# Expert weights in a ring of nine, tokens picked and put back by one-hot products, and the down weights' loads issued by ScalarE

## The chip, the core and the metric

The kernel runs on one core of a Trainium2 chip. TensorE (PE) multiplies, VectorE (DVE), ScalarE (ACT) and GpSimd (POOL) do the rest, and SyncE (SP) issues most of the DMAs. The core's 16 DMA engines bring data from HBM to the on-chip memory and back. The metric is the device time of one execution in microseconds; 1 MB is a million bytes here.

## The reference

One inference step of a decoder of two layers: 256 prompt tokens and 64 sample tokens, 320 in all, width 1024, float32 throughout. Layer 0 mixes by attention and retention, layer 1 by a state space model. After each mixer stands a mixture of 32 experts, which this change is about:

```python
eid = g[:, None] * MOE_PER_GROUP + ti            # two experts for each token
hb = xf[toks] @ w13[e]                           # 1024 -> 2 x 512
yb = (jax.nn.silu(hb[:, :D_EXPERT]) * hb[:, D_EXPERT:]) @ w2[e]   # 512 -> 1024
y = jnp.zeros((n_tok, d)).at[buf_tok].add(yb * buf_w[:, None])
```

An expert's `w13` is 4.19 MB and its `w2` 2.10 MB: 6.29 MB for an expert, 201.3 MB for a layer, and every expert of both layers is used. With the reference's inputs an expert gets 9 to 29 of the 640 assignments in layer 0 and 10 to 30 in layer 1. So with slots for 32 tokens, each layer needs exactly 32 blocks of tokens, one for each expert.

## The kernel before

`in_proj_phases` normalizes the input (`norm_phase` with the tag `n10`) and multiplies it by `w_in`, whose blocks of 384 columns go through a ring of four, `win_ring`. Each phase is a block of instructions of the five engines, and all engines wait for each other at the end of a block. Then follow the mixer, `out_proj_phase`, a norm, `routing_phase` (which expert, which slot) and `experts_phase`; layer 1 has the state space model and `glu_phase` ahead of the same norm, routing and expert phases, and a last norm ends the program.

The expert phase before is a loop over blocks of 32 tokens with run-time conditions, three blocks to a round. For a block, POOL copies 32 row numbers and gathers the rows from HBM (`xg`); PE turns them (`xps`), and multiplies them by `w13` into `gu`, eight groups of 128 rows of the weights by four column strips. ACT takes the silu of the gate half, DVE multiplies by the other half (`hid`), PE turns the product (`hps`), DVE copies it (`hidT`), PE multiplies by `w2` into `yps`, and DVE copies the result to `y`. SP issues everything that moves: for block b+3 the two halves of `w13` and then `w2` into the buffers that block b has used, and four stores of `y` to a scratch tensor in HBM, `yblk`. Three blocks of weights have room at a time, nine loads of 2.10 MB; all nine are begun ahead of the expert phase, and the other 87 loads of a layer follow as buffers come free.

After the loop `Combination` (in the norm that follows) gathers each token's two result rows from `yblk`, six indirect DMAs of POOL, and DVE adds them to `h`, weighted. `yblk` is cleared once, at the start of the program, by eight DMAs of POOL.

Of the kernel before, what the change touches and what calls it, by code (L numbers as in the profile page):

```python
# [41 lines left out]
MAXB = NE + (2 * NTOK - NE) // SLOT  # L42

MINB = 2 * NTOK // SLOT
BUFS = 3

NBLK = -(-(MAXB + BUFS) // BUFS) * BUFS
# [93 lines left out]
class Core:  # L141
# [7 lines left out]
    def lasting_semaphores(self, ctx):  # L149

        def sem(name):
            return ctx.enter_context(self.nc.semaphore(name))

        self.cleared = sem("yblk_cleared")
        self.gathered = [[sem(f"gathered{li}{b}") for b in range(BUFS)] for li in range(2)]
        self.combined = [sem(f"yg_got{m}") for m in range(2 * TILES)]
        self.w13_ready = [[sem(f"w13_ready{li}{b}") for b in range(BUFS)] for li in range(2)]
        self.w2_ready = [[sem(f"w2_ready{li}{b}") for b in range(BUFS)] for li in range(2)]

# [39 lines left out]
def norm_phase(k, tag, gain, chunks, store, ahead=None, later=None, behind=None, gain_at=None, combine=None):  # L199
# [9 lines left out]
    with k.phase() as ctx:  # L209
# [11 lines left out]
        added, warm = k.sem(f"added_{tag}"), k.sem(f"warm_{tag}")  # L221
        if first:
            s_h, s_ident = [k.sem(f"h_ready{t}") for t in range(TILES)], k.sem("ident_ready")
        with nc.Block() as block:  # L224
# [18 lines left out]
            if combine:  # L243
                @block.gpsimd
                def _(pool):
                    combine.gather(pool)

            @block.scalar
            def _(act):
# [4 lines left out]
                for t in range(TILES):  # L254
# [3 lines left out]
                    if combine:  # L258
                        act.wait_ge(added, t + 1)
# [12 lines left out]
            def _(dve):  # L272
                nc.vector.memset(ss[:], 1.0).then_inc(cleared, 1)
                o = Own(dve, own)
                if combine:
                    for t in range(TILES):
                        combine.add(o, t)
                        dve.sem_inc(added, 1)  # L278
# [34 lines left out]
def in_proj_phases(k, z, gain, mix, qt, load_later):  # L313
# [7 lines left out]
    NB, RING = 384, 4  # L321
    BLOCKS = IN_W // NB
    w = k.i["w_in_even"].rearrange("e (p c) n -> p (e c) n", c=KC)
    with k.phase() as ctx:
# [3 lines left out]
        wr = sb("win_ring", [P, RING, KC, NB])  # L328
# [7 lines left out]
        w_ready = [k.sem(f"win_ready{r}") for r in range(RING)]  # L336
# [14 lines left out]
        zero = sb("zero_rows", [P, D])  # L351
        zeroed, cleared = k.sem("zero_made"), k.cleared
# [26 lines left out]
        with nc.Block() as block:  # L379
            @block.sync  # L380
            def _(sp):
                for n in range(RING, BLOCKS):
                    sp.wait_ge(done[2], n // 2 - 1)
                    sp.dma_start(wr[:, n % RING], w[:, :, n * NB:(n + 1) * NB]).then_inc(w_ready[n % RING], 16)

            @block.gpsimd
            def _(pool):

                nc.gpsimd.memset(zero[:], 0.0).then_inc(zeroed, 1)
                pool.wait_ge(zeroed, 1)  # L390
                rows = k.d["yblk"].shape[0] - MINB * SLOT
                LOTS = 8
                assert rows % LOTS == 0 and rows // LOTS <= P
                lots = k.d["yblk"][MINB * SLOT:].rearrange("(n p) d -> n p d", n=LOTS)
                for n in range(LOTS):
                    pool.dma_start(lots[n], zero[0:rows // LOTS]).then_inc(cleared, 16)

# [14 lines left out]
                pool.wait_ge(cleared, 16 * LOTS)  # L412

            @block.tensor
            def _(pe):
# [54 lines left out]
                for n in range(BLOCKS):  # L470
                    r = n % RING
                    pe.wait_ge(w_ready[r], 16 * (n // RING) + 16)
# [586 lines left out]
def out_proj_phase(k, mix, behind):  # L1059
# [4 lines left out]
    with k.phase() as ctx:  # L1064
        wo = k.sb(ctx, "wo", [P, KM, D])
# [64 lines left out]
def moe_route(k, ctx, li):  # L1130

    return {
        "slot_tok": k.sb(ctx, f"slot_tok{li}", [SLOT, NBLK], U32),
        "dest": k.sb(ctx, f"dest{li}", [P, TILES, 2], U32),
        "weight": k.sb(ctx, f"weight{li}", [P, TILES, 2]),
        "experts": k.sb(ctx, f"experts{li}", [1, NBLK], I32),
        "total": k.sb(ctx, f"total{li}", [1, 1], I32),
    }


class ExpertWeights:

# [1175 lines left out]
```

## Time and profile before

| what | value |
|---|---|
| three runs, median (lowest to highest) | 1737.28 us (1736.96 to 1739.55) |
| the profiled execution, its own time | 1732.96 us |
| its span, first to last instruction | 1731.1 us |
| PE busy in the span | 68% |
| DVE, ACT, POOL busy | 26%, 14%, 9% |
| moved by DMA, mean rate | 492.79 MB, 285 GB/s |
| read from HBM | 470.29 MB |
| mean granted TensorE clock | 0.794 of full speed |

The profiled execution takes 4.3 us less than the median of the runs, so a sum made against it is to be raised by that much to be compared with timed runs. The span has two stretches, about 408 to 870 us and 1228 to 1691 us, in which the DMA engines are never idle: the two expert phases. Elsewhere PE or DVE work with DMA mostly waiting.

### The profile page before, as it was taken

Reading aid. Unit: us, or ns where it says so; the run is one execution under the profiler, and the core shown is the slowest. Engines: PE = TensorE matmul, PEld = TensorE weight load, DVE = VectorE, ACT = ScalarE, POOL = GpSimd, SP = SyncE. Lnnn points to the kernel's source line nnn. Section 1 sums busy time; section 2 is a strip of 40 time slices with the busy share of each in tenths; the row PEclk is TensorE's granted clock in tenths of the full one; section 3 lists DMA queues with packets and bytes.
Section 4 is the critical chain, followed back from the end, with each engine's and each line's share of the span. In section 5 each row is a group of like instructions: output and inputs, shape, how many; then the busy total and the mean of one; then the engine's idle time right before and its main releaser. Section 6 shows DMA issues by size and latency. Waiting matters only on the chain. (4 is left out here: it accounts for less than half of the span.)

```text
span 1731.1 us, 28355 instructions
## 1 busy us (share of the span) xinstructions
PE 1178.1 (68%) x10943; PEld 703.4 (41%) x10943; DVE 450.5 (26%) x1062; ACT 249.8 (14%) x383; POOL 162.4 (9%) x233
## 2 busy tenths in 40 slices
PE   5999887956766675666735357993676666666661
PEld 3555664343433333333325246533443333333331
DVE  1014554041110001010137997125110100100112
ACT  1010212011101101110114133202110110110011
POOL 1100001001000000000012900000100000000001
PEclk8999879957977777787765569895787877777776
DMA  9322354756999999999952002726699999999994
GB/s 320 122 97 74 126 167 164 316 194 241 397 418 415 412 412 416 412 407 411 427 151 59 1 1 99 270 101 242 255 403 411 413 408 411 415 412 408 413 427 138
DMA packets 88789, 492.79 MB, mean 285 GB/s; under 512 B 20508, under 2 KB 46364, under 8 KB 63484
## 3 DMA queue, kind: packets, MB, share of 16 engines
q1 hardware_dynamic: 80596, 472.56, 68.7%
q0 software_dynamic: 5696, 17.70, 3.1%
q10 hardware_dynamic: 2448, 1.87, 0.5%
q8 instruction: 32, 0.52, 0.1%
q14 instruction: 17, 0.14, 0.0%
HBM read 470.29 MB, written 21.79 MB: 284 GB/s over the span
## 5 line engine op out<-in xcount | busy, mean ns | idle before, releaser
L1537 PE MATMUL gu<-w,xgT_e 128*32 128x256 f32 x3456 | 293.8, 514 | 194.0 <-DMA w<-in_moe_w 188.1
L1537 PEld LDWEIGHTS gu<-w,xgT_e 128*32 128x32 f32 x3456 | 136.7, 146 | 331.2 <-DMA w<-in_moe_w 192.9
L1556 PE MATMUL yps<-w,hidT_e 128*32 128x256 f32 x2048 | 162.5, 473 | 24.6 <-DVE hidT_e L1580 24.6
L1578 DVE TENSOR_TENSOR hid_e<-gu,act_g_e 64x256 f32<-64x256 f32 x64 | 27.4, 428 | 559.0 <-ACT act_g_e L1566 559.0
L1566 ACT ACTIVATE act_g_e<-gu 64x256 f32<-64x256 f32 x64 | 24.0, 375 | 841.2 <-PE gu L1537 841.2
L477 PE MATMUL z_ps<-win_ring,xT 128*128 128x384 f32 x384 | 130.2, 496 | 8.2 <-PEq L224 8.2
L1549 PE MATMUL hps<-ident,hid_e 32*64 32x32 f32 x1024 | 73.2, 279 | 67.6 <-DVE hid_e L1578 67.6
L1549 PEld LDWEIGHTS hps<-ident,hid_e 32*64 32x64 f32 x1024 | 68.0, 209 | 96.5 <-issue 96.5
L1556 PEld LDWEIGHTS yps<-w,hidT_e 128*32 128x32 f32 x2048 | 71.6, 132 | 85.5 <-issue 33.6
L477 PEld LDWEIGHTS z_ps<-win_ring,xT 128*128 128x128 f32 x384 | 73.0, 194 | 58.2 <-issue 12.7
L1566 ACT ACT_TABLE_LOAD x64 | 82.1, 1283 | 39.3 <-issue 18.2
L1514 POOL COPY idx_e<-slot_tok 32x1 uint32 x64 | 11.5, 179 | 787.0 <-PE xps L1531 722.3
L1531 PEld LDWEIGHTS xps<-ident,xg_e 32*128 32x128 f32 x512 | 61.1, 198 | 44.6 <-issue 44.6
L1531 PE MATMUL xps<-ident,xg_e 32*128 32x32 f32 x512 | 68.1, 273 | 12.3 <-DMA xg_e<-scratch_xn,idx_e 12.3
L1583 DVE COPY y_e<-yps 128x256 f32<-128x256 f32 x64 | 27.2, 425 | 177.8 <-PE yps L1556 177.8
L1537 PE MATMUL gu<-wg_first,xgT_e 128*32 128x256 f32 x640 | 48.3, 468 | 21.6 <-DMA wg_first<-in_moe_w 20.4
L1517 POOL DMA_INDIRECT xg_e<-scratch_xn,idx_e x64 | 56.2, 879 | 50.9 <-POOL idx_e L1514 50.9
L1085 PE MATMUL op_acc<-wo,mixT 128*128 128x512 f32 (+1 forms) x144 | 55.1, 606 | 0.5 <-ACT mixT L1116 0.5
L1580 DVE COPY hidT_e<-hps 128x128 f32<-128x128 f32 x64 | 18.7, 292 | 85.0 <-PE hps L1549 85.0
L1537 PEld LDWEIGHTS gu<-wg_first,xgT_e 128*32 128x32 f32 x640 | 23.3, 134 | 42.9 <-DMA wg_first<-in_moe_w 21.3
L1984 PE MATMUL s_ps<-ident,s_fs 128*128 128x128 f32 x64 | 15.1, 384 | 37.0 <-DVEq L1945 37.0
L1576 DVE COPY xgT_e<-xps 128x256 f32<-128x256 f32 x64 | 27.2, 425 | 40.0 <-PE xps L1531 39.9
(362 smaller groups left out, 1231.5 us busy)
## 6 DMA issues: line engine op xcount, KB each, us to landing
w<-in_moe_w SPq DMA_DIRECT2D x172, 2048.0 KB, 36.7
wg_first<-in_moe_w SPq DMA_DIRECT2D x20, 2048.0 KB, 34.4
win_ring<-in_w_in_even SPq DMA_DIRECT2D x12, 1536.0 KB, 10.5
scratch_yblk<-y_e SPq DMA_DIRECT2D x256, 32.0 KB, 32.9
wo<-in_w_out_even SPq DMA_DIRECT2D x4, 1536.0 KB, 11.5
wg_first<-in_s_w_glu SPq DMA_DIRECT2D x2, 2048.0 KB, 10.6
wg_rest<-in_s_w_glu SPq DMA_DIRECT2D x2, 2048.0 KB, 13.6
scratch_yblk<-zero_rows POOLq DMA_DIRECT2D x8, 496.0 KB, 9.0
```

Of the source, the lines that this page charges most:

```text
L477: last = nc.tensor.matmul(zp[:, t, n % 2, 0:NB], k.xT[:, c, P * t:P * (t + 1)], wr[:, r, c, :], start=c == 0, stop=c == KC - 1)
L1085: last = nc.tensor.matmul(out, mixT[:, c, P * t:P * t + ROWS[t]], wo[:, c, half * 512:(half + 1) * 512], start=c == 0, stop=c == KM - 1)
L1517: nc.gpsimd.indirect_dma_start(xg[p][:], None, k.d["xn"], bass.IndirectOffsetOnAxis(ap=idx[p][:], axis=0)).then_inc(gathered[p], 16)
L1531: last = nc.tensor.transpose(xps[:, c, :], xg[p][:, c:D:KC], k.ident[0:SLOT, 0:SLOT])
L1537: last = nc.tensor.matmul(gu[p][STRIP[q], 0:WIDE], xgT[p][:, c, :], wa[p][:, c, WIDE * q:WIDE * (q + 1)], start=c == 0, stop=c == KC - 1)
L1549: last = nc.tensor.matmul(hps[64 * q:64 * q + 64, 0, j * SLOT:(j + 1) * SLOT], hid[strip, j:WIDE:4], k.ident[strip, strip], start=True, st ...
L1556: last = nc.tensor.matmul(yps[p][STRIP[q], 0:WIDE], hidT[:, j, :], wb[p][:, j, WIDE * q:WIDE * (q + 1)], start=j == 0, stop=j == 3)
L1566: nc.scalar.activation(act_g[HI, :], gu[p][0:64, 0:WIDE], ACT.Silu).then_inc(silu, 1)
L1576: nc.vector.tensor_copy(xgT[p][:], xps[:]).then_inc(x_copied, 1)
L1578: nc.vector.tensor_tensor(hid[HI, :], gu[p][HI, 0:WIDE], act_g[HI, :], ALU.mult).then_inc(hidden, 1)
L1580: nc.vector.tensor_copy(hidT[:].rearrange("p j n -> p (j n)"), hps[:, 0, :]).then_inc(h_copied, 1)
L1583: nc.vector.tensor_copy(y[p][:], yps[p][:, 0:WIDE]).then_inc(y_copied, 1)
```

## The change

- **Picking and putting back.** For four experts at a time (a quad; 128 slots) DVE makes one-hot matrices from each token's slot number: `pick` (320 tokens by 128 slots) and `mixw`, the same with the token's weight in place of the one. PE multiplies the normalized rows, which still lie on chip, by `pick` (24 products, `xps`) and so gets the quad's tokens already turned; ACT and DVE copy half each to `xgT`. PE turns `mixw` (`back`, 3 products), and once a quad's results lie together in `y4`, multiplies them by `back` (6 products, `comb`), which DVE adds to `h`. The gather of rows, the stores to `yblk`, the combining gathers, the clearing of `yblk` and the store of the normalized rows go.
- **Ring of nine.** Weights go through nine slots of 2.10 MB in the order gate-up half, gate-up half, down (`WeightRing`). SP loads the two gate-up halves of expert e+3 once expert e has used its half (`first_used`, `gate_up`). ACT loads the down weights of e+3, right behind its two copies of expert e's result from `yps`; DVE copies the other two strips.
- **Written out.** The 32 experts are written out, with no conditions. Blocks beyond 32 tokens of an expert, if any, are done one by one in a loop behind (`more`); here it runs no block.
- **Around it.** The routing phase makes no lists of tokens any more. `k.clear()` (a block in which POOL clears semaphores) stands ahead of each expert layer too. The tables of the first mixer are loaded at the start of the in-projection's block, no longer in the norm's block ahead of it.

```diff
+    def load(self, sp, unit):
+        slot = unit % RING
+        sp.dma_start(self.slots[slot], self.source(unit // UNITS, unit % UNITS)).then_inc(self.k.ring_ready[self.li][slot], 16)
...
         def ahead(sp):
-            for r in range(RING):
+            for r in range(SLOTS_IN):
                 sp.dma_start(wr[:, r], w[:, :, r * NB:(r + 1) * NB]).then_inc(w_ready[r], 16)
-            for t, name in ((rope, "rope"), (xpos, "xpos"), (causal, "causal")):
-                sp.dma_start(t[:], k.c[name]).then_inc(tables, 16)
-            load_later(sp)
...
             @block.sync
             def _(sp):
-                for n in range(RING, BLOCKS):
+                for t, name in ((rope, "rope"), (xpos, "xpos"), (causal, "causal")):
+                    sp.dma_start(t[:], k.c[name]).then_inc(tables, 16)
+                load_later(sp)
+                for n in range(SLOTS_IN, BLOCKS):
...
+                for unit in range(RING, UNITS * NE):
+                    e, what = divmod(unit - RING, UNITS)
+                    if what == 0:
+                        sp.wait_ge(first_used, e + 1)
+                        ring.load(sp, unit)
+                    elif what == 1:
+                        sp.wait_ge(gate_up, e + 1)
+                        ring.load(sp, unit)
...
+                gather(0)
+                for b in range(NE):
...
+                    if i == 2:
+                        turn_back(q)
+                    ring.wait(pe, UNITS * b)
+                    gate_up_products(pe, x, units, gu[b % 2], 0).then_inc(first_used, 1)
+                    ring.wait(pe, UNITS * b + 1)
+                    gate_up_products(pe, x, units, gu[b % 2], 1).then_inc(gate_up, 1)
+                    if i == 0 and q:
+                        combine(q - 1)
+                    if i == 1 and q + 1 < QUADS:
+                        gather(q + 1)
                     pe.wait_ge(hidden, b + 1)
...
+                    hidden_turns().then_inc(h_turned, 1)
                     pe.wait_ge(h_copied, b + 1)
...
+                    ring.wait(pe, UNITS * b + 2)
+                    down_products(units[2]).then_inc(y_done, 1)
+                combine(QUADS - 1)
...
                     act.wait_ge(gate_up, b + 1)
+                    if b:
+                        act.wait_ge(hidden, b)
+                    S.activation(act_g[HI, :], gu[b % 2][0:64, 0:WIDE], ACT.Silu).then_inc(silu, 1)
...
+                    act.wait_ge(y_done, b + 1)
+                    if i == 0 and q >= 2:
+                        act.wait_ge(combed, NO * (q - 1))
+                    S.copy(y4[q % 2][STRIP[i], 2 * WIDE:3 * WIDE], yps[STRIP[2], 0:WIDE])
+                    S.copy(y4[q % 2][STRIP[i], 3 * WIDE:], yps[STRIP[3], 0:WIDE]).then_inc(ycopied_a, 1)
+                    if UNITS * b + 2 + RING < UNITS * NE:
+                        ring.load(act, UNITS * b + 2 + RING)
...
             out_proj_phase(k, mix, wo, early)
+            k.clear()
+            moe_layer(k, 0, routes[0], ring, place, RING - 3)
```

On SP, at the start of the program, the first norm's block ends with the branch at L224. Before, the loads of eleven tables stand ahead of that branch:

```order
L341 DMA win_ring<-in_w_in_even 128x8x384 x4
L343 DMA rope<-table_rope 128x48
L343 DMA xpos<-table_xpos 128x384
L343 DMA causal<-table_causal 128x512
L602 DMA mixer_dmat<-table_dmat 128x1024
L602 DMA mixer_dmat_s<-table_dmat_s 64x512
L602 DMA mixer_dq<-table_dq 128x24
L602 DMA mixer_dk<-table_dk 128x8
L602 DMA mixer_dk_s<-table_dk_s 64x64
L602 DMA mixer_dc<-table_dc 128x8
L602 DMA mixer_own<-table_own 128x256
L602 DMA mixer_heads<-table_heads 128x512
```

In the changed program the same queue of SP reads, at that place:

```order
L330 DMA win_ring<-in_w_in_even 128x8x384 x4
L224 UNCONDITIONAL_BRANCH
L364 UNCONDITIONAL_BRANCH
L367 DMA rope<-table_rope 128x48
L367 DMA xpos<-table_xpos 128x384
L367 DMA causal<-table_causal 128x512
L579 DMA mixer_dmat<-table_dmat 128x1024
```

The loads have moved behind the block's end, into the block in which PE already multiplies by `w_in`.

On PE, in the expert phase of a layer before, this is one block of the loop (the ISA and register rows are the conditions and the waits on counts):

```order
L1481 COMPARE_AND_BRANCH
L1527 ISA
L1528 REGISTER_ALU
L1531 MATMUL xps<-ident,xg_e 128x32 x8
L1533 REGISTER_ALU
L1534 ISA
L1537 MATMUL gu<-w_00,xgT_e 32x256 x32
L1549 MATMUL hps<-ident,hid_e 64x32 x8
L1556 MATMUL yps<-w_00,hidT_e 32x256 x16
```

In the changed program a quad, from its first expert to the beginning of the third, reads on PE (here the second quad of the layer):

```order
L1410 MATMUL gu<-ring,xgT_e 32x256 x32
L1449 MATMUL comb<-token_rows,back_e 128x512 x4
L1451 MATMUL comb<-token_rows,back_e 64x512 x2
L1418 MATMUL hps<-ident,hid_e 64x32 x8
L1426 MATMUL yps<-ring,hidT_e 32x256 x16
L1410 MATMUL gu<-ring,xgT_e 32x256 x32
L1434 MATMUL xps<-pick_e,token_rows 128x128 x24
L1418 MATMUL hps<-ident,hid_e 64x32 x8
L1426 MATMUL yps<-ring,hidT_e 32x256 x16
L1440 MATMUL hps<-ident,mixw_e 128x128 x2
L1440 MATMUL hps<-ident,mixw_e 128x64
```

The eight turns of each expert are gone; for each quad there are 24 products that pick, 3 that turn the weights and 6 that put back (`token_rows` in the `comb` rows is where `y4` lies), between the gate-up products and the turns of `hid`.

On ACT, where before an expert's block held a silu with its table load and nothing else, an expert now reads:

```order
L1586 ACTIVATE act_g_e<-gu 64x256
L1592 COPY token_rows<-yps 32x256
L1593 COPY token_rows<-yps 32x256
L1133 DMA ring<-in_moe_w 128x4096
L1586 ACTIVATE act_g_e<-gu 64x256
```

The silu of the next expert stands behind the two copies and the issue of a load.

## Rows read from the trace of the kernel before

**Rows 1.** The page's part 2: the span in 40 equal slices.

```profile
DMA  9322354756999999999952002726699999999994
GB/s 320 122 97 74 126 167 164 316 194 241 397 418 415 412 412 416 412 407 411 427 151 59 1 1 99 270 101 242 255 403 411 413 408 411 415 412 408 413 427 138
```

**Rows 2.** Windows; last three columns: granted clock, DMA busy share, GB/s.

```profile
300.00:330.00 30.00, 30.00 (x80) 10.66 (x80) 0.00 (x0) 0.00 (x0) 0.00 (x0) 1.00 1.01 429
420.00:425.00 5.00, 3.57 (x61) 2.08 (x53) 0.72 (x2) 1.66 (x2) 0.00 (x0) 1.00 1.01 373
425.00:440.00 15.00, 12.38 (x196) 7.98 (x192) 2.42 (x6) 1.66 (x2) 2.10 (x4) 1.00 1.01 411
408.00:870.00 462.00, 312.31 (x3728) 175.46 (x3724) 48.63 (x124) 51.40 (x62) 29.43 (x56) 0.80 1.01 412
```

**Rows 3.** Waits between 440 and 830 us: total, times, longest.

```profile
PE gu L1537 <- DMA w<-in_moe_w: 93.4, 23, 5.5
```

**Rows 4.** DMA issues between 440 and 830 us: KB each, us to landing.

```profile
w<-in_moe_w SPq DMA_DIRECT2D x76, 2048.0 KB, 37.9
scratch_yblk<-y_e SPq DMA_DIRECT2D x100, 32.0 KB, 33.2
```

**Rows 5.** Timeline of PE: a block for which the weights are there.

```profile
426.63 3.66 PE L1537 MATMUL gu<-w,xgT_e 128*32 128x256 f32 x64 [0.59 <-DVE xgT_e L1576]
...
432.86 1.93 PE L1556 MATMUL yps<-w,hidT_e 128*32 128x256 f32 x32 [0.38 <-DVE hidT_e L1580]
```

**Rows 6.** Timeline of PE: the first block of layer 0, at the lower clock.

```profile
403.30 6.00 PE L1537 MATMUL gu<-w,xgT_e 128*32 128x256 f32 x64 [0.60 <-DVE xgT_e L1576]
...
411.89 3.41 PE L1556 MATMUL yps<-w,hidT_e 128*32 128x256 f32 x32 [0.39 <-DVE hidT_e L1580]
```

**Rows 7.** Timeline and groups: the nearest operations to the added ones.

```profile
L2049 PE MATMUL s_ps<-s_cs,s_x 128*40 128x128 f32 x128 | 15.7, 290 | 8.5 <-DVEq L2143 8.5
358.77 4.75 PE L308 MATMUL turned_ps_n<-ident,token_rows 128*128 128x128 f32 x24 [7.36 <-DVE token_rows L289]
329.80 21.61 PE L1085 MATMUL op_acc<-wo,mixT 128*128 128x512 f32 x58
393.14 0.65 DVE L1428 TENSOR_SCALAR ohb_r<-ohb_r,token 128x108 f32<-128x108 f32 x3
```

**Rows 8.** Timeline of SP: issues of a 2.10 MB load (the second column is how long).

```profile
293.50 0.81 SPq L1183 DMA_DIRECT2D w<-in_moe_w  x1
...
415.50 0.33 SPq L1183 DMA_DIRECT2D w<-in_moe_w  x1
...
609.77 5.03 SPq L1183 DMA_DIRECT2D w<-in_moe_w  x1
```

**Rows 9.** Timeline: the end of the first norm's block.

```profile
15.54 0.42 DVE L294 COPY xT<-turned_ps_n 128x256 f32<-128x256 f32 x1 [0.38 <-PE turned_ps_n L308]
...
22.85 0.43 SPq L602 DMA_DIRECT2D mixer_heads<-table_heads  x1
...
23.73 23.59 PE L477 MATMUL z_ps<-win_ring,xT 128*128 128x384 f32 x64 [8.23 <-PEq L224]
```

**Rows 10.** Timeline: the end of routing, and the first reload.

```profile
390.63 0.17 DVE L1410 TENSOR_TENSOR blk_r<-blk_r,q_r 128x6 f32<-128x6 f32 x1
...
395.76 0.19 DVE L1433 CAST experts<-aps 1x54 int32<-1x54 f32 x1
...
407.15 2.79 SPq L1187 DMA_DIRECT2D w<-in_moe_w  x2
```

**Rows 11.** Timeline: from the last block's copy to the next norm's sums.

```profile
875.76 0.42 DVE L1583 COPY y_e<-yps 128x256 f32<-128x256 f32 x1 [2.15 <-PE yps L1556]
...
883.61 1.28 ACT L252 ACT_TABLE_LOAD   x1 [12.08 <-PEq L180]
...
899.91 1.06 ACT L260 ACTIVATE s_cs<-h 64x1024 f32<-64x1024 f32 x1 [1.59 <-DVEq L278]
...
901.09 0.17 DVE L283 TENSOR_SCALAR ss_n<-ss_n 128x4 f32<-128x4 f32 x1 [1.27 <-ACT s_cs L260]
```

More of the change, by code:

```diff
@@ L40 @@
 SLOT = 32
[L42 to L47, printed above, removed]
+MORE = (2 * NTOK - 1) // (SLOT + 1)
+MORE_ROUND = 4
+MORE_ROUNDS = -(-MORE // MORE_ROUND)
+QUAD = 4
+QUADS = NE // QUAD
+STRIPS, WIDE = 4, D // 4
+STRIP = [slice(32 * q, 32 * q + 32) for q in range(STRIPS)]
+HI = slice(64, 128)
+UNITS = 3
+RING = 9
 G5, C5, S5 = 64, 16, 64
@@ L196, in ps, with norm_phase @@
         return ctx.enter_context(self.nc.psum_tensor(name, shape, F32))
[L199 removed]
+def norm_phase(k, tag, gain, chunks, store, ahead=None, later=None, behind=None, gain_at=None):
     nc = k.nc
@@ L1436, in experts_phase @@
-def experts_phase(k, li, route, weights):
+                V.tensor_copy(route["experts"][:], aps[0:1, 0:64])
+def experts_phase(k, li, route, ring, place):
     nc = k.nc
-    ROUNDS = NBLK // BUFS
-    yblk = k.d["yblk"].rearrange("(b s) d -> b s d", s=SLOT)
-    STRIPS, WIDE = 4, D // 4
-    STRIP = [slice(SLOT * q, SLOT * (q + 1)) for q in range(STRIPS)]
-    HI = slice(64, 128)
+    V, S = nc.vector, nc.scalar
+    OUTS = [(t, half) for t in range(2) for half in range(2)] + [(2, 0)]
+    NO = len(OUTS)
+    xn = place.xn
@@ new lines, in experts_phase @@
+        one = [sb(f"one{j}", [P, TILES, P]) for j in range(2)]
+        pick = [sb(f"pick{b}", [P, TILES, P]) for b in range(2)]
+        part = sb("part", [P, TILES, P])
+        mixw = [sb(f"mixw{b}", [P, TILES, P]) for b in range(2)]
+        back = [sb(f"back{b}", [P, NTOK]) for b in range(2)]
+        xgT = [sb(f"xgT{b}", [P, KC, P]) for b in range(2)]
+        act_g, hid = sb("act_g", [P, WIDE]), sb("hid", [P, WIDE])
+        hidT = sb("hidT", [P, 4, SLOT])
+        y4 = [place.all[:, D * b:D * (b + 1)] for b in range(2)]
@@ new lines, in experts_phase, with h_part, gate_up_products @@
+        m_added, m_own, passed = k.sem("m_added"), k.sem("m_own"), k.sem("m_passed")
+        PER_MORE = 21
+        def h_part(t, half):
+            return k.h[0:ROWS[t], t, half * 512:(half + 1) * 512]
+        def gate_up_products(pe, x, units, out, half):
+            for c in range(4 * half, 4 * half + 4):
+                for q in range(STRIPS):
+                    at = (c % 4) * D + WIDE * q
+                    last = nc.tensor.matmul(out[STRIP[q], 0:WIDE], x[:, c, :], units[half][:, at:at + WIDE],
+                                            start=c == 0, stop=c == KC - 1)
+            return last
@@ L1522, in _, with load @@
+                sp.wait_ge(y_done, NE)
+                def load(b):
+                    sp.wait_ge(m_y, b + 1)
+                    e = sp.value_load(route["experts"][0:1, bass.ds(b, 1)], min_val=0, max_val=NE - 1)
+                    for what in range(UNITS):
+                        sp.dma_start(ring.slots[what], ring.source(e, what)).then_inc(m_ready, 16)
+                more(sp, load)
+                sp.sem_inc(passed, 1)
             @block.tensor
             def _(pe):
-                pe.sem_inc(x_turned, BUFS)
@@ L1622, in s5_layer @@
+                more(dve, step)
+def s5_layer(k, zT, gain, rows, glu, room):
     with k.phase() as sc:
```

566 lines of the change are left out of this document (307 added, 259 removed).

## The prediction

> **What bounds the kernel now.** First the slices: in two long stretches the DMA line stands at 9 with 400 to 430 GB/s; elsewhere it is mostly below [rows 1]. The window puts the first from 408 to 870 us, some 462.5 us at a busy share of 1.01 [rows 2]; the second is as long in the slices. They are the expert phases, in which the 87 reloads of each layer run. The waits say the same from PE's side: in 390 us it waited 93.4 us for weights, 23 times [rows 3], so PE is not the limit there. The window holds the reloads of 29 blocks, so the pace is 462.5 / 29 = 15.95 us for a block. Weights already there, PE needs 8.2 us from the first gate-up product to the end of the down products, at full clock [rows 5]; in the first block, at a lower clock, 12.0 us [rows 6].
>
> What moves in a block: 6.29 MB of weights, 32 gathered rows of 4 KB (0.13 MB), 0.13 MB of stores in four pieces of 32 KB [rows 4]. 6.55 MB in 15.95 us is 411 GB/s, the window's rate. With weights alone, the window at 300 to 330 us (also at share 1.01) gives 429 GB/s [rows 2].
>
> **The reloads, the main term.** The change takes gathers and stores away; 87 loads of 2.097 MB, 182.5 MB, remain for each layer. At 429 GB/s that is 425.3 us in place of 462.5, **-37.2 us a layer**. Bounds: at 412 GB/s, if the small pieces cost only their bytes, 442.8 us, -19.7. I take 429: the row is for these very loads, the queue full.
>
> This holds while there is always a load under way, so PE, ACT and DVE must need less than 14.7 us an expert. Removed from PE: eight turns and their copy, which stand outside the 8.2 us. Added for each quad: 24 products that pick, each two passes like the f32 products of L2049, 15.7 / 128 = 0.123 us a pass, 5.9 us; by the turns of L308 at a low clock, 4.75 / 24 = 0.198 us, 9.5 us [rows 7]. Putting back is 12 passes of 512 columns at 21.61 / 58 = 0.373 us [rows 7], 4.5 us, or 9 at half the clock. The three turns of weights add under 1 us. At full clock a quad takes 4 x 8.2 + 5.9 + 4.5 + 0.8 = 44 us against 58.8 us of loads; at the low clock 4 x 12.0 + 9.5 + 9 + 1.2 = 67.7. Which clock? While blocks follow each other without a wait for weights, the granted clock is 1.00; over the phase, with waits in nearly each block, 0.80 [rows 2]. So if PE falls behind the loads its waits vanish and the full clock is what the row shows: 44 us, and it catches up. A quad's two long experts (about 13 and 14 us at full clock) lie within the two experts' loads queued ahead. DVE's additions (six to `h`, 15 short ones for the one-hots of the next quad) run while PE multiplies; without that cover the 15 cost some 4 us a quad, still within 58.8.
>
> **ACT's issue.** It stands behind the copies of `yps`, and behind it waits the next silu, for which DVE's product, PE's turns and the down products wait in turn. Its price was 0.33 us with few loads queued, 5.03 us in the middle of the phase [rows 8]. Which applies? SP's slow issues come with some 38 us to landing [rows 4], at 7 DMAs per 15.95 us some 16 queued. At 293.50 us the last of ten loads issued in a row (four of the output weights, six of experts) took 0.81 us [rows 8]. The changed kernel queues at most six loads on SP's ring and three on ACT's. I take 0.4 us, hidden: the next gate-up products take 3.7 us at least. If it were 5 us, ACT would be ready about 6 us after the down products (copies 0.9), 2.2 us late an expert: 44 + 9 = 53 us a quad, still under 58.8. So this edit neither gains nor loses by itself.
>
> **Ahead of the phase.** Routing loses its lists: from L1410 to the last copy 5.3 us [rows 10], against six short operations, about 1.2 us; three corrections of `nblk` and `first` go too, 0.6 us. From there to the first reload the gather chain goes: 407.15 - 395.95 = 11.2 us, of which 3.9 is first gate-up products and issue, which stay, so 7.3 [rows 10, 6]. Added: a clearing block (I take 0.6 us), a block change 0.4, the first one-hots, 16 operations at about 0.65 / 3 = 0.22 us and a little more for 128 columns [rows 7], 4.1 us, the first picking, 5.9 to 9.5, I take 8 as PE comes from the lower clock, and two copies 0.9. Sum 14.0 - 4.1 - 0.6 - 7.3 = **+2 us a layer** (0 to +5).
>
> **Behind the phase.** From the last load (about 870 [rows 2]) to the next norm's sums at 901.09 were 31.1 us [rows 11]: last products, exit, six gathers from `yblk` and their additions. In the change: half the gate-up products 2.5 (1.8 to 3), to the down products 2.6, these 2.7 (1.9 to 3.4) [rows 5, 6], copies 0.9, putting back 6.5 (4.5 to 9), last additions 1.4, the exit through the empty loop 4, the norm's table load 1.3 and three squares of 1.1, 5 with what lies between [rows 11]: 25.6 us. The exit is not in the trace; it lies between 0.4 us, a mere block change, and 883.61 - 876.18 = 7.4 us, all that passes now from the last copy to the next block, stores included. **-5.5 us a layer** (-12 to +2).
>
> Here the gate-up half is taken as the last to land; were it the down weights, as now, the end would be 2.5 us earlier. The Trainium skill, DMA: Bandwidth & Descriptors, "Queues, rings and completion order", says that each DMA engine takes turns between the rings that hold work for it, a packet at a time. By it ACT's few loads overtake SP's, and the sum would be the one given; no row here shows two such rings loaded.
>
> **The in-projection.** The first norm's work ended at 15.96 us, SP issued tables until 23.28, and PE began at 23.73 after 8.23 us of idling for the end of the block [rows 9]. With the tables behind the block's end PE can begin at about 16.3, if the first 1.5 MB of `w_in` have landed; with the input, `ident` and the gain ahead of them that is 3.4 MB, there by about 11 us at the first slice's 320 GB/s [rows 1]. **-7.4 us**, passed on, since PE works without a break from there. What would be late next is the second block of `w_in`, needed 13 us later. The zeros' 4 MB go as well.
>
> **Sum.** -7.4 + 2 x (2 - 37.2 - 5.5) = -88.8. The profiled execution's own 1732.96 becomes 1644.2; the runs' median lies 4.3 above it, so 1648.5.
>
> **Rivals.**
> 1. The rate stays at 412 GB/s, because small packets cost their bytes alone or the two rings disturb each other: -7.4 + 2 x (2 - 19.7 - 5.5) = -53.8, 1683.5. Against it the 429 row; for it, that no row shows two hardware rings at work. 0.12.
> 2. The loads pause: a wait in the written-out chain (picking or putting back ahead of the turns, DVE's one-hots ahead of a product) lets an expert take 15.3 to 15.9 us: 1685 to 1730. For it the 67.7 us at the low clock, against it the full clock without waits. 0.06.
> 3. Slower: the rate with two rings falls. The break-even is 182.5 MB in 462.5 + 7.2 us, 389 GB/s. At 373, as in the 5 us from 420 [rows 2], it is 489 us, +27 a layer: -7.4 + 2 x (2 + 26.7 - 5.5) = +39, 1776. That the whole stretch, with POOL's gathers beside SP's loads, ran at 412 [rows 2] speaks against it. 0.03. The Trainium skill, same page, "Where 436 GB/s comes from", holds that HBM's side binds at about 358 GB/s for a core; by that figure the reloads would take an estimated 510 us and the change lose; the 429 and 412 GB/s of the windows contradict it here [rows 2].
> 4. Slower: PE stays at the low clock (half the full one) throughout: 67.7 / 4 = 16.9 us an expert, 32 x 16.9 = 541 in place of 472 us, 1850 or so; it decides from about 16.1 us an expert on. 0.03.
> 5. That the change doesn't do what it says (ACT's issue held as SP's was) costs nothing, as worked out.
>
> **How the numbers follow.** The forecast (0.75) reaches from 1631 (436 GB/s, start 0, end -8) to 1668; rivals 1 and 2 lie above it. The range 1632 to 1685 leaves out part of the forecast's low end, rival 2 and the slower ones, under 2 in 10. 0.2% is 3.5 us, about what a measurement can tell from no change: faster 0.93, within 0.01, slower 0.06.
>
> **What would show it.** DMA share at 1.0 and about 428 GB/s from the first reload to the last, an expert every 14.7 us; PE's waits for gate-up weights at each quad's short experts, at its long ones hardly any; ACT's issues near 0.4 us; the first `z_ps` product at about 16 us; some 25 us from the last load to the norm's sums. Wrong would be: windows in the phase with DMA below 0.95, ACT's issues of 5 us with silus late behind them, PE at a clock of 0.5 without waits.

## The result, and the profile after

| | before | after |
|---|---|---|
| median (lowest to highest), 4 runs each | 1737.12 us (1730.51 to 1739.55) | 1695.70 us (1689.96 to 1697.69) |
| profiled execution, its own time | 1732.96 us | 1689.96 us |
| span | 1731.1 us | 1688.2 us |
| moved by DMA, mean rate | 492.79 MB, 285 GB/s | 465.18 MB, 276 GB/s |

The changed kernel is faster: ratio 0.9762 (95%: 0.9725 to 0.9799). But it gains 43.0 us between the profiled executions where 88.8 were forecast, and 1695.7 us lies above the range.

The page of the changed kernel, engines and slices:

```profile
PE 1370.8 (81%) x11415; PEld 848.1 (50%) x11415; DVE 560.0 (33%) x1374; ACT 232.7 (14%) x481; POOL 76.6 (5%) x88
...
PEclk9999978966778877886875578896677887698797
DMA  7422453743899999999931002625379999999992
GB/s 232 149 75 76 150 177 152 312 168 143 353 427 426 426 427 427 427 425 426 414 93 33 0 1 101 260 120 217 126 324 427 427 427 426 427 426 427 428 426 90
```

Inside the phases the rate is now 425 to 428 GB/s (414 in the slice in which layer 0's reloads end) where it was 397 to 427 [rows 1]. That step came true. But each phase begins with a weaker slice, 353 and 324 GB/s. The costliest groups say what is new (PEld is TensorE's loading of weights, the stationary side of a product; busy us, mean ns of one, idle before and its releaser):

```profile
L1434 PE MATMUL xps<-pick_e,token_rows 128*128 128x128 f32 (+1 forms) x768 | 255.7, 486 | 24.7 <-DVEq L1647 16.9
L1410 PE MATMUL gu<-ring,xgT_e 128*32 128x256 f32 x3456 | 222.3, 411 | 34.9 <-DMA ring<-in_moe_w 33.3
L1434 PEld LDWEIGHTS xps<-pick_e,token_rows 128*128 128x128 f32 (+1 forms) x768 | 202.5, 328 | 81.6 <-issue 46.9
```

The picking is PE's largest group: 255.7 us for 768 passes, 0.333 us a pass, where the forecast took 0.123 to 0.198. PE is busy 81% of the span, and its waits for gate-up weights between 440 and 830 us are down to a seventh of the 93.4 us that the same stretch had before [rows 3] (total, times, longest):

```profile
PE gu L1410 <- DMA ring<-in_moe_w: 12.8, 4, 6.9
```

The start of layer 0's phase, in the timeline (start, duration) and in windows (length, then busy us and instructions of PE, PEld, DVE, ACT and POOL; last three columns: granted clock, DMA share, GB/s):

```profile
385.67 16.28 PE L1434 MATMUL xps<-pick_e,token_rows 128*128 128x128 f32 x48 [8.51 <-DVEq L1647]
...
406.35 54.74 SPq L1133 DMA_DIRECT2D ring<-in_moe_w  x10
...
412.26 3.64 PE L1410 MATMUL gu<-ring,xgT_e 128*32 128x256 f32 x64
...
412.52 0.37 ACTq L1133 DMA_DIRECT2D ring<-in_moe_w  x1
...
417.01 16.07 PE L1434 MATMUL xps<-pick_e,token_rows 128*128 128x128 f32 x48 [1.11 <-DVEq L1671]
...
438.29 0.35 ACTq L1133 DMA_DIRECT2D ring<-in_moe_w  x1
...
439.06 4.19 PE L1410 MATMUL gu<-ring,xgT_e 128*32 128x256 f32 x64
```

```profile
407.00:432.00 25.00, 22.53 (x178) 16.48 (x170) 5.40 (x20) 1.48 (x4) 0.00 (x0) 0.75 1.00 417
432.00:439.00 7.00, 6.61 (x55) 3.45 (x54) 1.67 (x4) 1.30 (x3) 0.00 (x0) 0.50 0.04 14
450.00:842.00 392.00, 343.75 (x3441) 208.17 (x3430) 95.04 (x246) 36.33 (x94) 0.00 (x0) 0.80 1.01 427
842.00:848.00 6.00, 4.65 (x84) 3.02 (x80) 1.55 (x4) 1.10 (x3) 0.00 (x0) 0.92 0.41 175
```

Two gathers of 16 us are to be seen: one ahead of all reloads, one in the second expert. During the second the loads run dry. Five have been asked for when it begins (two halves and the down weights into expert 0's slots, two halves into expert 1's), 10.5 MB, 24.6 us at 427 GB/s from 407 us on; at 432 the DMA stops. The next load is ACT's, which stands behind the second expert's down products; it is issued at 438.29, and at 439 loads move again. From 450 to 842 us it is never idle.

The end of the phase, and how long the loads of either ring took from issue to landing (KB each, us):

```profile
863.28 0.17 DVE L1675 TENSOR_SCALAR dmore_e<-dest 128x6 f32<-128x6 f32 x1
...
872.01 1.28 ACT L247 ACT_TABLE_LOAD   x1 [15.31 <-PEq L180]
...
876.80 0.17 DVE L272 TENSOR_SCALAR ss_n<-ss_n 128x4 f32<-128x4 f32 x1 [4.66 <-ACT s_cs L253]
```

```profile
ring<-in_moe_w SPq DMA_DIRECT2D x112, 2048.0 KB, 30.8
ring<-in_moe_w ACTq DMA_DIRECT2D x39, 2048.0 KB, 15.1
```

From DVE's last operation to the next block's first, 8.56 us pass; ACT's loads land in half the time of SP's.

### The profile page after: what moved, and what is told of

Same layout as the page of the kernel before. It is cut to its first block and busy times, and to the rows that moved or that the text cites. A ratio compares the mean times of both kernels' runs of the same rounds, so it can differ in the third digit from the quotient of the medians.

```text
span 1688.2 us, 26396 instructions
## 1 busy us (share of the span) xinstructions
PE 1370.8 (81%) x11415; PEld 848.1 (50%) x11415; DVE 560.0 (33%) x1374; ACT 232.7 (14%) x481; POOL 76.6 (5%) x88
## 2 busy tenths in 40 slices
DMA packets 70142, 465.18 MB, mean 276 GB/s; under 512 B 14940, under 2 KB 32604, under 8 KB 44764
## 5 line engine op out<-in xcount | busy, mean ns | idle before, releaser
L1434 PE MATMUL xps<-pick_e,token_rows 128*128 128x128 f32 (+1 forms) x768 | 255.7, 486 | 24.7 <-DVEq L1647 16.9
L1410 PE MATMUL gu<-ring,xgT_e 128*32 128x256 f32 x3456 | 222.3, 411 | 34.9 <-DMA ring<-in_moe_w 33.3
L1434 PEld LDWEIGHTS xps<-pick_e,token_rows 128*128 128x128 f32 (+1 forms) x768 | 202.5, 328 | 81.6 <-issue 46.9
L1410 PEld LDWEIGHTS gu<-ring,xgT_e 128*32 128x32 f32 x3456 | 118.6, 120 | 129.4 <-DMA ring<-in_moe_w 39.7
L1426 PE MATMUL yps<-ring,hidT_e 128*32 128x256 f32 x1376 | 113.7, 487 | 20.1 <-DVE hidT_e L1660 20.1
L1664 DVE COPY token_rows<-yps 32x256 f32<-32x256 f32 x64 | 26.6, 415 | 179.0 <-PE yps L1426 179.0
L1426 PEld LDWEIGHTS yps<-ring,hidT_e 128*32 128x32 f32 x1376 | 48.9, 133 | 61.3 <-DVE hidT_e L1660 25.1
L1449 PE MATMUL comb<-token_rows,back_e 128*128 128x512 f32 x128 | 62.3, 619 | 2.0 <-DVE token_rows L1665 2.0
L1061 PE MATMUL op_acc<-ring,mixT 128*128 128x512 f32 (+1 forms) x144 | 55.1, 607 | 0.5 <-ACT mixT L1092 0.5
L1630 DVE TENSOR_TENSOR h<-comb,h 128x512 f32<-128x512 f32 x64 | 44.3, 692 | 16.5 <-PE comb L1449 16.4
L2088 PE MATMUL s_ps<-ident,s_fs 128*128 128x128 f32 x64 | 15.1, 385 | 36.7 <-DVEq L2049 36.7
## 6 DMA issues: line engine op xcount, KB each, us to landing
ring<-in_moe_w SPq DMA_DIRECT2D x112, 2048.0 KB, 30.8
ring<-in_moe_w ACTq DMA_DIRECT2D x39, 2048.0 KB, 15.1
win_ring<-in_w_in_even SPq DMA_DIRECT2D x12, 1536.0 KB, 10.5
```

The lines of the kernel that those rows point to most:

```text
L1061: last = nc.tensor.matmul(out, mixT[:, c, P * t:P * t + ROWS[t]], wo[:, c, half * 512:(half + 1) * 512], start=c == 0, stop=c == KM - 1)
L1410: last = nc.tensor.matmul(out[STRIP[q], 0:WIDE], x[:, c, :], units[half][:, at:at + WIDE], start=c == 0, stop=c == KC - 1)
L1426: last = nc.tensor.matmul(yps[STRIP[q], 0:WIDE], hidT[:, j, :], w2[:, at:at + WIDE], start=j == 0, stop=j == 3)
L1434: last = nc.tensor.matmul(xps[:].rearrange("p a b -> p (a b)")[:, c * n:(c + 1) * n], xn[0:r, t, c:D:KC], rows_of[0:r, t, 0:n], start=t == ...
L1449: return nc.tensor.matmul(to[:], lhs, y[0:n, half * 512:(half + 1) * 512], start=True, stop=True)
L1630: V.tensor_tensor(h_part(t, half), to[:], h_part(t, half), ALU.add).then_inc(made, 1)
```

## The experiments

**Theory.** The step that failed is the price of the picking. A gather of 16 us instead of 6 to 8 delays the first reload and then lets the loads run dry. **Rivals:** the two rings or ACT's late issue cost the loads their time; or the clock alone, not the product, makes the gather slow. Times below stand beside 1695.70 us; all ratios are to the kernel before, run beside.

**1. Later gathers left out.**

```diff
-                    if i == 1 and q + 1 < QUADS:
-                        gather(q + 1)
```

> The gathers of quads 1 to 7 and their copies are left out; all experts use the rows picked for the first quad, so the output is not the reference's. Theory (the gather in the second expert makes the loads pause): no idle DMA between the first and the last reload; first reload to last landing falls from 441 us to about 433 a layer, 1695.7 becomes about 1680 us; granted clock is 1.0 between waits for weights. Rival (the 14 us a layer by which the reloads miss the forecast come from two rings or from the late issue on ACT): the stretch stays at 440 us, 1693 to 1698.

1671.24 us, ratio 0.9631 (0.9615 to 0.9647). Windows of it, the first reloads and the rest:

```profile
408.00:450.00 42.00, 35.83 (x483) 19.64 (x475) 9.64 (x31) 4.84 (x13) 0.00 (x0) 0.82 0.99 413
450.00:838.00 388.00, 262.55 (x3043) 131.96 (x3037) 90.04 (x238) 32.07 (x86) 0.00 (x0) 0.83 1.00 425
```

No pause is left: first reload to last landing is 434 us (408 to 842) and 433 in layer 1, against 441 and 444. The profiled execution is 15.1 us shorter than the changed kernel's, the timed median 24.5 (the changed kernel's profiled execution is the shortest of its four, this one the longest). Both rings and ACT's issue are as they were, so the pause comes from the gather and its copies. Of the clock the expectation was wrong: with waits for weights back, the granted clock is 0.83 on the mean.

**2. The stationary rows side by side.** The picking's weights are 128 columns of `xn` that lie 32 bytes apart (`c:D:KC`). Here the norm writes `xn` by chunks, and the columns are neighbours.

```diff
+                    if tag.startswith("n2"):
+                        o_xn = o_xn.rearrange("r (c p) -> r p c", c=KC)
...
-xn[0:r, t, c:D:KC],
+xn[0:r, t, c * P:(c + 1) * P],
```

> The normalized rows of the expert layers are stored by chunk, so that the weights of the picking products (128 columns) lie side by side instead of 32 bytes apart; all else as in the changed kernel (1695.7 us). Stride theory: the 48 passes of a gather took 16.0 us because the strided weight load takes about 0.24 us whatever the clock; side by side a pass takes 0.16 to 0.2 us, a gather 8 to 10 us, the first reload starts about 7 us earlier in each layer, the pause of the loads in the second expert (7 us) all but vanishes: 1666 to 1674 us. Rival, the product itself (two passes of f32 at 128 columns, at the clock granted there) costs 0.33 us however its weights lie: the gather stays at 15 to 16 us and the time within 4 us of 1695.7. The turns of the router's norm, whose weights lie side by side then too, tell the same: 0.197 us a turn before.

1675.21 us, ratio 0.9659 (0.9638 to 0.9681), just above the expected 1666 to 1674. The second gather of layer 0 and, in windows, that one and the first:

```profile
420.05 8.52 PE L1438 MATMUL xps<-pick_e,token_rows 128*128 128x128 f32 x48 [1.12 <-DVEq L1675]
```

```profile
421.00:428.00 7.00, 7.00 (x42) 5.41 (x40) 0.00 (x0) 0.00 (x0) 0.00 (x0) 1.00 1.00 431
389.00:404.00 15.00, 14.64 (x48) 11.28 (x48) 0.24 (x1) 0.00 (x0) 0.00 (x0) 0.50 0.00 0
```

In the phase a gather takes 8.52 us, 0.178 us a pass, at a clock of 1.00 throughout; the pause is gone (434 us in either layer, as with the gathers left out). But the first gather still takes 15.05 us, at a clock of 0.50 throughout: there the expectation of 8 to 10 us fell. Two things were mixed in the 16 us. In the changed kernel a gather in the middle of the phase shows both, in the timeline and in windows:

```profile
531.12 4.67 PEld L1434 LDWEIGHTS xps<-pick_e,token_rows 128*128 128x128 f32 x16 [1.47 <-DVEq L1671]
531.12 15.86 PE L1434 MATMUL xps<-pick_e,token_rows 128*128 128x128 f32 x48 [0.99 <-DVEq L1671]
...
536.01 0.55 PEld L1434 LDWEIGHTS xps<-pick_e,token_rows 64*128 64x128 f32 x2 [0.21 <-issue]
```

```profile
531.00:535.00 4.00, 3.88 (x13) 3.40 (x14) 0.44 (x2) 0.00 (x0) 0.00 (x0) 1.00 1.01 430
536.00:547.00 11.00, 11.00 (x35) 8.55 (x34) 0.00 (x0) 0.00 (x0) 0.00 (x0) 0.50 1.01 429
```

It begins at full clock (2.4 GHz), and yet the weight loads of the first 16 passes take 4.67 us, 0.29 us each; then, with nothing but these passes at work, the clock falls to 0.50 (1.2 GHz), and the other 32 take 10.97 us from 536.01 on, 0.34 each. The single loads, which overlap a little, say where the time goes (ns, least/median/most): first strided, in the changed kernel, from 531 to 535 us at a clock of 1.00 and from 537 to 546 us at 0.50; then side by side, in this run, from 420.5 to 428 us at 1.00 and from 390 to 403 us at 0.50.

```profile
L1434 PEld LDWEIGHTS xps<-pick_e,token_rows x14: 309/335/338, 531.1 to 535.0; 128*128 128x128 f32 x10, 64*128 64x128 f32 x4
L1434 PEld LDWEIGHTS xps<-pick_e,token_rows x28: 308/335/341, 536.8 to 545.6; 128*128 128x128 f32 x20, 64*128 64x128 f32 x8
...
L1438 PEld LDWEIGHTS xps<-pick_e,token_rows x43: 183/189/192, 420.4 to 427.8; 128*128 128x128 f32 x29, 64*128 64x128 f32 x14
L1438 PEld LDWEIGHTS xps<-pick_e,token_rows x43: 285/333/334, 389.7 to 402.9; 128*128 128x128 f32 x29, 64*128 64x128 f32 x14
```

A strided load takes 0.335 us at either clock; side by side it takes 0.189 us at full clock and as long as a strided one at half. So the stride costs much at 1.00 and little at 0.50 (0.34 us a pass against 0.31). The turns of the norms hinted at it: 24 strided ones take 4.72 us at full clock (from 11.07 us), and took 4.75 at the low one [rows 7]. The turns of the router's norm, of which the expectation speaks, run at 0.50 and gain nothing side by side: 4.86 us here, 4.70 strided in the changed kernel. The Trainium skill, SBUF — State Buffer, "Specifications (TRN2)", gives SBUF lines of 16 bytes and a penalty for each crossing to a new line; columns 32 bytes apart meet a new line each time, and 0.29 against 0.178 us at one clock agrees with that. At 0.50 the loads show no such penalty.

**3. PE kept busy ahead of the first gather.** While DVE makes the first one-hots, PE does 20 products of the gate-up form on weights that have landed, into a part of `gu` that is overwritten before it is read.

```diff
+                ring.wait(pe, 0)
+                wake = ring.slot(0)
+                for c in range(5):
+                    for q in range(STRIPS):
+                        at = (c % 4) * D + WIDE * q
+                        nc.tensor.matmul(gu[1][STRIP[q], 0:WIDE], wake[:, SLOT * c:SLOT * c + SLOT], wake[:, at:at + WIDE], start=True, stop=True)
                 gather(0)
```

Once on top of experiment 2:

> On top of the rows stored by chunk (1675.2 us): while DVE makes the first one-hots, PE does 20 products of the gate-up form on weights that are there already; their result is never read. Theory (the first gather of a layer takes 15.1 us and the later ones 8.5 because PE, idle before, stands at a granted clock of 0.50 through the whole of it): the clock is 1.00 when the gather begins and stays there, 8.5 us; 6 us a layer, 1662 to 1664 us. Rival, the clock does not rise in so short a time or falls back in the gather: 1674 to 1677.

and once alone:

> The changed kernel (1695.7 us), its strided weight loads kept, with only the 20 unread products ahead of the first gather. It tells the clock and the stride apart. Theory (strided, a pass takes 0.29 us even at a granted clock of 1.00, and the clock falls to 0.50 some 5 us into the gather): the first gather takes 15.5 to 16.5 us all the same, 1692 to 1698 us. Rival (the clock alone makes the pass slow; lying side by side gained only because it held the clock): the first gather takes 8 to 10 us, 1680 to 1684.

With the columns side by side: 1658.72 us, ratio 0.9562 (0.9539 to 0.9586), 16.5 us less than experiment 2, some 4 more than the theory gave. Its windows, the 20 products and then the first gather:

```profile
384.00:388.00 4.00, 4.00 (x40) 1.80 (x31) 3.05 (x14) 0.00 (x0) 0.00 (x0) 0.50 0.00 0
389.00:396.00 7.00, 7.00 (x41) 5.43 (x41) 0.00 (x0) 0.00 (x0) 0.00 (x0) 1.00 0.00 0
```

The clock rises and stays, the first gather takes 9.1 us (8.5 in layer 1). With the columns 32 bytes apart the same edit gives 1690.06 us, ratio 0.9737 (0.9718 to 0.9755), below the expected 1692 to 1698, but the interval overlaps the changed kernel's. Its first gather, and the clock in it:

```profile
388.85 15.87 PE L1435 MATMUL xps<-pick_e,token_rows 128*128 128x128 f32 x48
```

```profile
390.00:392.00 2.00, 2.00 (x8) 1.76 (x7) 0.00 (x0) 0.00 (x0) 0.00 (x0) 1.00 0.00 0
394.00:404.00 10.00, 10.00 (x31) 7.78 (x31) 0.00 (x0) 0.00 (x0) 0.00 (x0) 0.50 0.00 0
```

It has full clock for some 4 us, gains 0.4 us from it and falls back to 0.50. So the stride is the first cause, and the clock pays only once the stride is gone; the rival that the clock alone makes the gather slow falls.

**4. The one-hot as the stationary side.** On top of experiment 2: 12 passes with 512 columns moving, two copies, eight turns.

```diff
+                    last = nc.tensor.matmul(xps[:, half], rows_of[0:r, t, :], xn[0:r, t, half * 512:(half + 1) * 512],
+                                            start=t == 0, stop=t == TILES - 1)
...
+                last = nc.tensor.transpose(xps[:].rearrange("p a b -> p (a b)")[:, c * P:(c + 1) * P], xg[c // 4][:, c % 4 * P:(c % 4 + 1) * P], k.ident[:])
```

> The picking turned round, on top of the rows stored by chunk (1675.2 us): the one-hot is the stationary side, the normalized rows are the moving side in stretches of 512 columns (12 passes in place of 48), two copies, eight turns, and the old copies. Theory (a pass pays mostly for its weight load and for the clock, columns are cheap): in the phase 12 x 0.43 + 8 x 0.2 = 6.8 us in place of 8.5, which nothing waits for; the first one, at half the clock, 10.3 + 0.9 + 1.6 = 12.8 in place of 15.1: 2 us a layer, 1670 to 1672 us; if the long passes raise the clock before they are done, up to 5 us a layer, 1665. Rival, that the copies and turns in between eat it up or that a wait arises in the third expert: 1674 to 1680.

1663.68 us, ratio 0.9597 (0.9571 to 0.9623): 11.5 us less, more than expected. The twelve passes begin at 0.50 and take 10.3 us in layer 0 (7.55 in layer 1); the clock rises about 1 us before the last is done, so that turns and first gate-up products run at full clock. From the norm's sums to the first reload it is 53.7 and 51.3 us in the two layers, against 59.0 and 59.1 in experiment 2.

**5. Down weights on SP.** The last edit of the title undone alone: SP loads them in the order of the ring, after `y_done`.

```diff
+                    else:
+                        sp.wait_ge(y_done, e + 1)
+                        ring.load(sp, unit)
...
-                    if UNITS * b + 2 + RING < UNITS * NE:
-                        ring.load(act, UNITS * b + 2 + RING)
```

> The down weights are loaded by SP, in the order gate-up, gate-up, down, each after its slot is free, instead of by ACT behind its copies of y. Theory (ACT's issue neither gains nor loses by itself): the pause at the second expert stays 7 us, the pace stays 427 GB/s, 1691 to 1700 us; the last landing is then that of the down weights, so the end may come up to 2.5 us a layer sooner. Rival (two rings are worth something: SP held by an unfinished expert starts the next gate-up loads late): some 0.5 us or more an expert, over 1710 us.

1688.45 us, ratio 0.9717 (0.9683 to 0.9751): below the expected 1691 to 1700, but the interval overlaps the changed kernel's. The stretch of the reloads is as long (443 and 440 us, the pause included), so two rings bring the loads nothing. From the last landing to the next norm's sums it is 25.1 us in either layer, against 28.8 and 26.5.

**6. One condition round the loop for further blocks.**

```diff
+            with eng.If(total > 0):
                 with eng.Fori(0, MORE_ROUNDS) as i:
```

> The changed kernel (1695.7 us) with one condition round the loop for further blocks: with no such block the five rounds of the loop are skipped at once. Theory (the exit through the empty loop is 5.6 us of what stands between the last addition and the next norm, 8.5 us in layer 0 and 5.6 in layer 1, the rest is the block that clears semaphores): 3 to 4 us less in each layer, 1688 to 1690. Rival, that the time goes into leaving the blocks and loading code: within 1 us a layer, 1694 to 1698.

1685.20 us, ratio 0.9700 (0.9675 to 0.9726), below the expected 1688 to 1690. From DVE's last operation to the next block's first the trace has 4.94 us in layer 0 and 1.83 in layer 1, against 8.56 and 5.61: the empty rounds cost 3.6 and 3.8 us. That is 7.4 of the 10.5 us of the medians; the rest lies within the intervals.

**7. Tables alone.** The kernel before, with the tables' loads behind the end of the norm's block and nothing else.

```diff
-            for t, name in ((rope, "rope"), (xpos, "xpos"), (causal, "causal")):
-                sp.dma_start(t[:], k.c[name]).then_inc(tables, 16)
-            load_later(sp)
```

(The three lines stand at the start of SP's part of the next block instead.)

> The kernel before with one edit of the change: the eleven tables of the first mixer are loaded at the start of the in-projection's block instead of ahead of the end of the norm's block. Theory: PE's first in-projection product starts at about 16.5 us instead of 23.7, the whole passes on: 1737.1 becomes 1729 to 1730. Rival: a table is late for POOL or DVE later, or the second block of the weights is, and part of it is lost again: 1732 to 1737.

1726.01 us over 8 runs, ratio 0.9945 (0.9928 to 0.9962): 6.6 to 12.5 us less by the interval. PE's first product starts a little ahead of where the theory put it, and the gain is still whole at the norm's sums ahead of the first expert phase (348.97 us against 356.77):

```profile
15.82 14.43 PE L477 MATMUL z_ps<-win_ring,xT 128*128 128x384 f32 x44 [0.76 <-PEq L224]
```

**8. Together.** Side by side, PE kept busy, down weights on SP, one condition:

> Rows stored by chunk, PE kept busy ahead of the first gather, the down weights' loads on SP, one condition round the loop for further blocks. If the gains add: 1663 from the warmed clock, less 2.5 us a layer for the down weights landing last, less 3 us a layer at the exit: 1650 to 1654 us. If the down weights on SP gained in the changed kernel only because of the slow gather: 1656 to 1660.

1648.05 us, ratio 0.9486 (0.9465 to 0.9508): this beats both kernels, and lies a little below the 1650 to 1654 of gains that add. One pause is left. In layer 1 the second gather, its columns side by side, begins at full clock, loses it after some 2.4 us without a wait, and takes 13.12 us; a little later the loads stand still for some 3 us:

```profile
1191.42 13.12 PE L1439 MATMUL xps<-pick_e,token_rows 128*128 128x128 f32 x48 [1.12 <-DVEq L1685]
```

```profile
1191.50:1193.50 2.00, 2.00 (x12) 1.54 (x12) 0.43 (x1) 0.00 (x0) 0.00 (x0) 1.00 1.04 442
1194.00:1204.00 10.00, 10.00 (x34) 7.53 (x33) 0.00 (x0) 0.00 (x0) 0.00 (x0) 0.50 1.01 429
1207.00:1210.00 3.00, 3.00 (x30) 1.15 (x22) 0.28 (x1) 0.28 (x1) 0.00 (x0) 0.50 0.05 22
```

So columns side by side make such a slow gather rare, not impossible. In the four runs with them (experiments 2 and 3 and the first two versions here) 53 of the 56 gathers behind a layer's first take 8.5 to 9.4 us. The other two slow ones take 15.06 us, at 0.50 from the start, behind waits of 2 and 3 us for weights. The same with the down weights on ACT:

> The version with all four edits (1648.05 us), but with the down weights' loads on ACT again, behind its copies of y, as in the changed kernel: the place of those loads priced alone, where no gather makes the loads pause. Theory (the place matters only at the end: on ACT the loads of the down weights overtake those of the last gate-up halves, which then land last, so the last expert's whole chain stands behind the last landing): behind the last landing 22 to 25 us in place of 19.8, 1652 to 1656 us. Rival, that ACT's issue costs nothing at all: 1646 to 1650. Rival, that it holds the next silu in every expert: 1665 or more.

1655.87 us, ratio 0.9533 (0.9510 to 0.9557), apart from the former: ACT's place costs about 8 us by the medians. Behind the last landing stand 26.3 and 20.8 us (22 to 25 were expected) against 19.8 and 19.8, 7.5 us in all. First reload to last landing is 433 and 434 us against 433 and 438; the 4 us more fit the pause above, so that the profiled executions differ by 5.0 us. The last expert of layer 0, PE's timeline, first with SP, then with ACT:

```profile
832.58 1.93 PE L1415 MATMUL gu<-ring,xgT_e 128*32 128x256 f32 x32 [2.44 <-DMA ring<-in_moe_w]
...
837.54 1.93 PE L1431 MATMUL yps<-ring,hidT_e 128*32 128x256 f32 x32 [0.92 <-DMA ring<-in_moe_w]
```

```profile
831.42 3.64 PE L1431 MATMUL yps<-ring,hidT_e 128*32 128x256 f32 x32 [0.39 <-DVE hidT_e L1673]
834.84 4.81 PE L1415 MATMUL gu<-ring,xgT_e 128*32 128x256 f32 x64
...
842.15 1.93 PE L1431 MATMUL yps<-ring,hidT_e 128*32 128x256 f32 x32 [0.39 <-DVE hidT_e L1673]
```

With SP the down weights land last, and PE waits for them with everything else done; with ACT they are there when PE comes to them, and the last expert's gate-up products, both halves, begin as the last half lands (834.84 and 835 us); their 4.81 us are at a clock of 0.50 in part. Last, the version of experiment 4 with the same additions:

> The version with all four edits (1648.05 us), with the one-hot as the stationary side, 512 columns moving, then turned, in place of the 48 passes. The first picking at full clock: 5.2 + 0.9 + 0.8 to 1.6 = 7 to 7.7 us in place of 8.5, 1 us a layer, and nothing in the phase: 1645 to 1648. Rival, that the gather still makes an expert in the phase late: then 1640 to 1644.

1646.26 us, ratio 0.9488 (0.9474 to 0.9502): no difference from 1648.05 that the intervals would carry.

## Why the prediction was wrong

The terms, measured between the profiled executions (the norm's sums ahead of the phase stand at 356.77 us before and 348.88 after):

| term, layer 0 | predicted | measured |
|---|---|---|
| in-projection | -7.4 | -7.9 |
| norm's sums to first reload (51.2 to 58.1 us) | +2 | +6.9 |
| first reload to last landing (462.5 to 441 us) | -37.2 | -21.5 |
| last landing to next norm's sums (30.6 to 28.8 us) | -5.5 | -1.8 |

Layer 0's three make -16.4, layer 1's together -17.6 (545.76 to 528.19 us between its norms' sums), the stage between the layers -1.1: with the first term -43.0, the whole of the difference.

- **Failed: "the first picking, 5.9 to 9.5, I take 8" and "24 products that pick ... 0.123 us a pass".** Measured 16.28 us, 0.34 us a pass. The two rows it was priced by [rows 7] were not of its kind: L2049 loads 40 columns of weights, L308 turns, and turns take 0.197 us at either clock. The stride of the stationary columns was not looked at. Cost: 8.3 us in each layer ahead of the reloads; that the term is only 4.9 us over its forecast in layer 0 means that the rest of it was summed 3.4 us too high.
- **Failed: "if PE falls behind the loads its waits vanish and the full clock is what the row shows ... it catches up".** In the gather the clock fell to 0.50 without any wait (experiment 2). It fell between the gathers too, behind waits of 1.0 and 0.4 us inside an expert. From the third gather to the fourth PE waited for no weights at all, and the quad took 57.4 us at a mean clock of 0.79, not 44 us, just under the loads' 58.8 (second line: a stretch between those gathers):

```profile
473.74:531.12 57.38, 52.54 (x511) 32.47 (x511) 14.37 (x38) 5.43 (x14) 0.00 (x0) 0.79 1.01 427
502.00:505.00 3.00, 3.00 (x32) 1.53 (x28) 0.00 (x0) 0.00 (x0) 0.00 (x0) 0.50 1.00 426
```

The premise, "while blocks follow each other without a wait for weights, the granted clock is 1.00", was read from 15 us [rows 2]. The trace of before contradicts it some 11 us earlier, in the first block, whose weights were there: the clock had risen and fell again, and its down products took 3.41 us [rows 6].

```profile
409.00:411.00 2.00, 0.95 (x20) 0.67 (x12) 0.43 (x1) 1.61 (x2) 0.00 (x0) 1.00 0.96 401
412.00:414.00 2.00, 2.00 (x20) 0.87 (x24) 0.00 (x0) 0.00 (x0) 0.00 (x0) 0.50 1.04 442
```

- **Failed with it: "a quad's two long experts (about 13 and 14 us at full clock) lie within the two experts' loads queued ahead".** The second expert took 26.8 us (412.26 to 439.06), and not two experts' loads were queued but five, the sixth standing behind that expert's own down products. Cost: 7 us in layer 0, 8.5 in layer 1 (no load moves there from about 1236 to 1244.5 us). This is rival 2's mechanism (its 1685 to 1730 us held the result), but at one place of each phase, not in every expert. Two of the prediction's own signs of being wrong came: a DMA share below 0.95 in the phase (0.04 from 432 to 439 us) and PE at 0.50 without waits.
- **Right: the rate.** 427 GB/s was measured for the 429 taken; rivals 1 and 3 fall. What remains of 441 - 425.3 = 15.7 us beside the pause: 2 for the rate, 3.5 for the last 6 us at 175 GB/s, when one load is left, and the ramps at the start and behind the pause.
- **Mis-sized: the end, "the exit through the empty loop 4".** It took 8.56 and 5.61 us; its bound of 7.4 was passed in layer 0, where the block that clears semaphores follows. The empty rounds are 3.6 to 3.8 of it.
- **Right: the in-projection** (experiment 7), and **ACT's issue**: 0.33 to 0.37 us each for the 0.4 taken. That the place "neither gains nor loses by itself" holds for the pace, not for the end: the 2.5 us given for the other order of landing came out as 1.0 to 6.5 us a layer. The Trainium skill, DMA: Bandwidth & Descriptors, "Queues, rings and completion order", by which the rings take turns, agrees: 15.1 us to landing on ACT's ring, 30.8 on SP's.
- **Not met: rivals 4 and 5.** PE was not at 0.50 throughout: the mean clock of the phase was 0.80, with 0.50 in most of each gather and for a few us at a time elsewhere.

With the gathers at 9.1 and 8.5 us, near what had been priced, the kernel takes 1658.72 us: 37 of the missed 47 us come back with them. The exit and the order of landing bring it to 1648.05. So the rate of the loads was right; the price of one operation and the clock were not. That 1648.05 is almost the forecast's 1648.5 is in part chance: some 8 us of it come from the down weights landing last, which the forecast had left out of its sum. Where the last few us between the medians and the profiled executions of single experiments went stays open; they lie within the intervals.

## What to carry to other kernels

Price a new product by a row with the same stationary columns, the same stride and no turn among the candidates; where there is none, take the spread into the range, for it may decide which engine is the limit. A stage that is bound by loads on the mean can still run dry at its first long step, before the queue is deep: count the loads that are queued at that moment. And a second ring changes what lands last: at the end of a phase put the load last whose work behind it is shortest.

## What had not been expected of the hardware

- Stationary columns 32 bytes apart cost 0.29 us a pass against 0.178 side by side, both at a granted clock of 1.00; a single load took 0.335 us at 1.00 and at 0.50 alike, against 0.189 and 0.333 side by side.
- The clock fell from 1.00 to 0.50 in the middle of unbroken products. All 16 gathers of the changed kernel took 15.7 to 16.3 us; with columns side by side 3 of 56 within a phase were slow, and one of these lost the clock on the way (experiment 8).
- The same 48 passes, side by side, ran 15.05 us at 0.50 from first to last when PE had been idle, and 8.5 to 9.1 us, nearly all at 1.00, when 4.5 us of gate-up products stood ahead.
- The last 6 us of a layer's reloads moved 175 GB/s, 1.05 MB, half a load. That a load alone under way gets only about half the rate is read from this; no run tests it.
